# Rows turned and halved by one product, GpSimd's transfers in another order, and three of four gate chunks on VectorE

### What is the reference?

```python
mod = silu(c) @ w_ada + b_ada                      # w_ada is 2048 x 6144
shift, scale, gate = split(mod, 3)
h = rms_norm(x, norm_g) * (1 + scale) + shift
a_q, a_kv, a_gate, a_silu, b_in, b_silu, c_q, c_kv, c_iq, c_ik, c_iw, c_silu = split(h @ w_in)
# A: attention over compressed blocks, top 16 selected blocks, a window of 512, gated
# B: trailing means of 2, 4, 8, 16 rows, times a 128 x 128 matrix for each group
# C: attention over the top 256 (prompt: 128) keys by a relu indexer
mixed = concat(o_a * silu(a_s), o_b * silu(b_s), o_c * silu(c_s))
y = x + gate * (mixed @ w_out)
```

### What was edited?

- Turning a row chunk: the transposition of the own rows now multiplies by a 128 x 64 matrix that adds the two halves, and that of the sample rows by a 128 x 4 one; VectorE's `add_halves` is gone, and ScalarE and VectorE read the bank.
- Gate chunks 8, 9 and 10 are no longer in TensorE's stream. Their 12 MB come as 24 tiles of 512 KB into three buffers, issued by SyncE between tiles of the stream; VectorE multiplies and accumulates them, four operations of 128 x 512 a tile; TensorE sums over the partitions with 24 one-column products (`gate_sum`), at the ends of blocks 2, 3 and 4. Only the last gate chunk stays a product with the silu of c, in units 0 and 1.
- Nine rounds of `sample_top` move from the places that the gate work takes to later ones.
- GpSimd writes the repeated bias after `f_done`, gathers the rest of the pages sooner, loads the bias after row chunk 2, and sends the old window and pool rows near the end.
- The gate is turned to rows once, written to DRAM and read back repeated; the 16 products before w_out are gone, and VectorE multiplies by it straight from the bank, without ScalarE's copy.

```diff
+ADA_CHUNKS = [4 * part + n for n in range(4) for part in range(2)] + [11]
 OUT_ASIDE = [(1, 0), (1, 1)]
+GATE_LOADS = {("row", 0, 0): (3, 4, 5, 6), ("row", 0, 1): (7, 8), ("row", 0, 2): (9, 10), ("row", 1, 0): (11, 12, 13, 14, 15, 16),
+              ("row", 1, 1): (17, 18), ("row", 1, 2): (19,), ("row", 1, 3): (20,), ("kv", 4, 0): (21, 22), ("w1p", 0, 2): (23,)}
+N_GATE = 24
...
-        order += ada(i)
+    order += ada(8)
...
+            def gate_load(m):
+                if m >= 3:
+                    sp.wait_ge(ga_ok, 4 * (m - 2))
+                sp.dma_start(gt[m % 3][:, :], I["gate_tiles"][m // 2][:, 1024 * (m % 2):1024 * (m % 2) + 1024]).then_inc(s_gt[m % 3], 16)
...
+                if order[n] == ("row", 0, 0):
+                    sp.wait_ge(w_used, used("w1", 1, 3))
+                    for m in range(3):
+                        gate_load(m)
                 sp.dma_start(ring[n % NS][:, :], I["stream"][n]).then_inc(w_in[n % NS], 16)
-                if order[n] == ("ada", 11, 3):
-                    sp.wait_ge(sp_ok, 1)
+                for m in GATE_LOADS.get(order[n], ()):
+                    gate_load(m)
+                if order[n] == ("out", 0, 3):
+                    sp.wait_ge(un_s, 1)
                     sp.dma_start(aside[0][:, :], I["stream"][len(order)]).then_inc(w_aside[0], 16)
-                if order[n] == ("out", 0, 3):
                     sp.wait_ge(q_s, NU)
                     sp.dma_start(aside[1][:, :], I["stream"][len(order) + 1]).then_inc(w_aside[1], 16)
...
+            pool.wait_ge(f_done, 1)
+            pool.dma_start(d_rep.rearrange("p (h x) -> p h x", h=12), bass.AP(d_rows.tensor, d_rows.offset + SC0, [[0, NQ], [XL, 12], [1, TXL]])).then_inc(b_rep, 16)
             pool.wait_ge(kv_ev, 1)
             pool.dma_start(O["ikT"], ikT[:, OWN0:TT]).then_inc(ik_sent, 16)
+            pool.wait_ge(kc_ok, 1)
+            pool.wait_ge(vc_ok, 1)
+            for i in range(REST_EARLY, NPG):
+                gather(rest[:, i * 768:(i + 1) * 768], I["pool_rest"], i, s_rest)
             pool.wait_ge(kn_ok, 1)
             pool.dma_start(O["kvT"][KV_OUT.index(("ck", 0))], ckT[:, OWN0:TT]).then_inc(d_out, 16)
-            pool.wait_ge(b_out, 16)
-            pool.dma_start(d_rep.rearrange("p (h x) -> p h x", h=12), bass.AP(d_rows.tensor, d_rows.offset + SC0, [[0, NQ], [XL, 12], [1, TXL]])).then_inc(b_rep, 16)
...
             send(0)
-            pool.wait_ge(kc_ok, 1)
-            pool.wait_ge(vc_ok, 1)
-            for i in range(REST_EARLY, NPG):
-                gather(rest[:, i * 768:(i + 1) * 768], I["pool_rest"], i, s_rest)
             send(1)
             send(2)
-            pool.dma_start(O["win_old"], I["win_rows"]).then_inc(d_out, 16)
-            pool.dma_start(O["pool_old"], I["pool_rows"]).then_inc(d_out, 16)
             pool.wait_ge(ws_ev, 5)
             pool.wait_ge(wkp_ok, 4)
+            send(3)
+            pool.wait_ge(w_used, used("row", 2, 3))
...
-            send(3)
+            send(4)
+            send(5)
...
             send(12)
+            pool.dma_start(O["win_old"], I["win_rows"]).then_inc(d_out, 16)
+            pool.dma_start(O["pool_old"], I["pool_rows"]).then_inc(d_out, 16)
             pool.wait_ge(q_o, NU)
             pool.wait_ge(uo_ps, 1)
             pool.dma_start(xres[:, :], I["x_own"]).then_inc(s_xr, 16)
+            pool.wait_ge(gr_ok, 1)
+            pool.dma_start(bass.AP(d_gate.tensor, d_gate.offset, [[P, KD], [D, 2], [1, P]]), grt[:, :]).then_inc(gd_out, 16)
+            pool.wait_ge(gd_out, 16)
+            pool.dma_start(grow[0:NQ, :], bass.AP(d_gate.tensor, d_gate.offset, [[0, NQ], [1, D]])).then_inc(g_in, 16)
+            pool.dma_start(grow[NQ:NR, :], bass.AP(d_gate.tensor, d_gate.offset + D, [[0, DT], [1, D]])).then_inc(g_in, 16)
...
+            def gate_sum(i):
+                pe.wait_ge(ga_ok, 32 * (i + 1))
+                pe.wait_ge(kn_std, 1)
+                if i:
+                    pe.wait_ge(gt_ev, i)
+                for x in range(4):
+                    for b in range(2):
+                        last = mm(bank[5][:, 2 * x + b:2 * x + b + 1], ga[b][:, x * P:(x + 1) * P], ones[:, 0:1], start=True, stop=True)
+                last.then_inc(gs_ps, 1)
...
             def turn_rows(c):
                 pe.wait_ge(rc_a, c + 1)
+                if c == 0:
+                    pe.wait_ge(kn_std, 1)
+                    pe.wait_ge(os_ok, 1)
+                elif c == BIN + 1:
+                    pe.wait_ge(rt_b, 1)
+                else:
+                    pe.wait_ge(rc_f, split(c - 1))
                 if c == BIN:
                     for x in range(4):
                         last = tr(bank[4][:, x * NB:(x + 1) * NB], qtm[c % 2][0:NB, x * P:(x + 1) * P], con[0:NB, 0:NB])
                     last.then_inc(rt_ps, 1)
                     return
-                if c == 0:
-                    pe.wait_ge(kn_std, 1)
-                elif c == BIN + 1:
-                    pe.wait_ge(rt_b, 1)
-                    pe.wait_ge(kn_std, len(NORMED))
-                else:
-                    pe.wait_ge(rc_z, split(c) - 1)
-                if c == BIN + 2:
-                    pe.wait_ge(pl_m, 1)
                 for x in range(4):
-                    tr(bank[4][:, x * P:(x + 1) * P], qtm[c % 2][:, x * P:(x + 1) * P], ident)
-                for x in range(4):
-                    last = tr(bank[5][:, x * P:(x + 1) * P], qside[:, x * P:(x + 1) * P], ident)
+                    mm(bank[4][:, x * NR:x * NR + NQ], qtm[c % 2][:, x * P:(x + 1) * P], own_sum[:, :], start=True, stop=True)
+                    last = mm(bank[4][:, x * NR + NQ:(x + 1) * NR], qside[:, x * P:(x + 1) * P], con[:, K_SEL:K_SEL + DT], start=True, stop=True)
                 last.then_inc(rt_ps, 1)
...
                 pe.wait_ge(pl_ok, 1)
                 pe.wait_ge(s_wp, 16)
-                pe.wait_ge(rc_z, split(4))
+                pe.wait_ge(kn_std, len(NORMED))
                 for g in range(4):
...
                      (1, 13): [(sample_sum, 0), (sample_dots, 1)], (2, 2): [(sample_sum, 1), (sample_dots, 2)], (2, 6): [(sample_sum, 2), (sample_dots, 3)],
-                     (2, 10): [(sample_sum, 3), (sample_dots, 4)], (2, 14): [(sample_sum, 4)],
-                     (3, 4): [(turn_rows, 0)], (3, 10): [(query_sum, 0)],
-                     (4, 4): [(turn_rows, 1)], (4, 10): [(query_sum, 1)],
+                     (2, 10): [(sample_sum, 3), (sample_dots, 4)], (2, 14): [(sample_sum, 4)], (2, 15): [(gate_sum, 0)],
+                     (3, 4): [(turn_rows, 0)], (3, 10): [(query_sum, 0)], (3, 15): [(gate_sum, 1)],
...
-            def gate_part(n):
-
-                if n < 8:
-                    ada(8 + n // 2, bank[7], range(2 * (n % 2), 2 * (n % 2) + 2))
-
             pe.wait_ge(vt_ev, 4)
-            gate_part(0)
             turn_values(4)
...
-                if u in (0, 2, 4):
-                    gate_sum(8 + u // 2)
+                if u == 3:
+                    last_gate_sum()
...
-                    gate_part(n + 2)
+                if n < 2:
+                    ada(8, bank[7], range(2 * n, 2 * n + 2))
...
+            tr(bank[1][0:32, 0:P], gateT[:, :], ident).then_inc(gr_ps, 1)
...
-            pe.wait_ge(g_ok, 1)
-            for n in range(4):
-                for x in range(4):
-                    last = mm(bank[GATE_BANKS[n]][0:NR, x * P:(x + 1) * P], gates3[:, 4 * n + x, :], ident, start=True, stop=True)
-            last.then_inc(ag_ps, 1)
...
+            def take_gate(i):
+                act.wait_ge(gs_ps, i + 1)
+                act.copy(gateT[:, 8 * i:8 * i + 8], bank[5][:, 0:8]).then_inc(gt_ev, 1)
...
+            act.wait_ge(gr_ps, 1)
+            act.copy(grt[:, :], bank[1][0:32, 0:P]).then_inc(gr_ok, 1)
             for n in range(4):
                 act.wait_ge(w_used, used("out", n, 3))
                 if n:
                     act.wait_ge(oc_ps, n)
                 act.copy(ownS[:, 0:512], bank[2 + n % 2][:, :]).then_inc(oc_a, 1)
-                act.wait_ge(oc_ps, n + 1)
-                act.copy(yrow[:, 512 * n:512 * n + 512], bank[5][0:NR, :]).then_inc(oc_c, 1)
...
+            def gate_halves(a, b):
+                for m in range(a, b):
+                    if m and m % 8 == 0:
+                        v.wait_ge(gs_ps, m // 8)
+                    v.wait_ge(s_gt[m % 3], 16 * (m // 3 + 1))
+                    for y in range(2):
+                        k = 2 * (m % 8) + y
+                        w = gt[m % 3][:, 512 * y:512 * y + 512]
+                        for b_ in range(2):
+                            c = cpad[:, 32 * k + b_:32 * k + b_ + 1]
+                            if k == 0:
+                                V.tensor_scalar(ga[b_][:, :], w, c, None, ALU.mult).then_inc(ga_ok, 1)
+                            else:
+                                v.wait_ge(ga_ok, 4 * m + 2 * y + b_ - 1)
```

(115 more changed lines are left out.)

18 lines of the change are left out of this document (4 added, 14 removed).

### Where does the old version spend its time?

How to read it: one execution, slowest core, us unless ns; L and a number is a source line. 1 busy time by engine, 2 the same in 40 slices (tenths; PEclk the granted TensorE clock), 3 DMA queues, 4 the chain that set the end, 5 groups by cost and what they waited for, 6 DMA issues and landing times.

```text
span 717.5 us, 8046 instructions; the slowest of 8 cores (693.4 to 717.5 us)
## 1 busy us (share of the span) xinstructions
PE 628.3 (88%) x3414; PEld 372.3 (52%) x3414; DVE 329.0 (46%) x510; ACT 95.6 (13%) x214; POOL 80.8 (11%) x110
## 2 busy tenths in 40 slices
PE   4095597899899999959899999999899998599996
PEld 0074464453369855345547885755745733366221
DVE  1242071011020239939896998498751323751111
ACT  2031110000003011000001130110110112321000
POOL 5300071000050040405000000002000000000000
PEclk9999697677888899979999999999999998889999
DMA  8899979979993079996866455384573589862691
GB/s 250 214 298 338 318 226 304 334 248 327 336 330 112 1 102 123 249 263 191 281 186 225 179 180 186 120 309 133 185 274 130 188 281 307 293 235 90 235 321 62
DMA packets 25899, 160.79 MB, mean 224 GB/s; under 512 B 4557, under 2 KB 4733, under 8 KB 9047
## 3 DMA queue, kind: packets, MB, share of 16 engines
q1 hardware_dynamic: 19296, 135.94, 57.1%
q0 software_dynamic: 5680, 23.10, 13.5%
q10 hardware_dynamic: 888, 1.25, 0.7%
HBM read 158.93 MB, written 4.17 MB: 227 GB/s over the span
## 4 chain that ended last, share of the span: by engine, by line
PE 69%; DMA 21%; DVE 5%; POOL 2%; issue 1%; ACT 1%; SPq 0%; DVEq 0%
PE bank L927 25%; DMA ring<-in_stream 19%; PE bank L651 7%; PE bank L887 4%; PE bank L604 4%; PE bank L1098 4%; PE bank L893 2%; PE bank L1104 2%; PE bank L880 2%; POOL raw L495 2%; PE bank L907 2%; PE bank L664 2%; DVE wkp L1531 1%; PE bank L711 1%; DVE st L1530 1%
## 5 line engine op out<-in xcount | busy, mean ns | idle before, releaser
L927 PE MATMUL bank<-hT,ring 128*128 128x258 f32 x832 | 198.3, 393 | 10.2 <-DMA ring<-in_stream 10.2
L927 PEld LDWEIGHTS bank<-hT,ring 128*128 128x128 f32 x832 | 159.4, 195 | 48.2 <-DMA ring<-in_stream 16.2
L651 PE MATMUL bank<-xt,ring 128*128 128x256 f32 x256 | 66.6, 425 | 8.7 <-DMA ring<-in_stream 8.6
L604 PE MATMUL bank<-ring,cpad 128*32 128x512 f32 x384 | 58.2, 695 | 17.8 <-DMA ring<-in_stream 17.8
L1548 DVE MAX8 st<-wrk 16x8 f32<-16x2052 f32 x32 | 73.2, 2288 | 1.1
L1549 DVE MATCH_REPLACE8 wrk<-st,wrk 16x2052 f32<-16x2052 f32 x32 | 72.6, 2269 | 0.0
L651 PEld LDWEIGHTS bank<-xt,ring 128*128 128x128 f32 x256 | 54.7, 216 | 23.6 <-DMA ring<-in_stream 13.6
L887 PE MATMUL bank<-ring,hT 128*64 128x512 f32 x224 | 53.1, 603 | 1.8 <-DMA ring<-in_stream 1.8
L1431 DVE TENSOR_TENSOR modT<-bank,vec 128x8 f32<-128x8 f32 x8 | 1.0, 162 | 83.8 <-PE bank L616 83.8
L887 PEld LDWEIGHTS bank<-ring,hT 128*64 128x64 f32 x224 | 14.0, 136 | 37.0 <-issue 33.4
L604 PEld LDWEIGHTS bank<-ring,cpad 128*32 128x32 f32 x384 | 9.4, 115 | 43.3 <-DMA ring<-in_stream 27.0
(11 more groups left out here) (365 smaller groups left out, 654.2 us busy)
## 6 DMA issues: line engine op xcount, KB each, us to landing
ring<-in_stream SPq DMA_DIRECT2D x123, 1024.0 KB, 9.3
hT<-in_xT SPq DMA_DIRECT2D x4, 1032.0 KB, 14.0
wf<-in_w_first POOLq DMA_DIRECT2D x1, 3808.0 KB, 21.7
aside<-in_stream SPq DMA_DIRECT2D x2, 1024.0 KB, 10.8
bias_repeated<-bias_rows POOLq DMA_DIRECT2D x1, 1728.0 KB, 26.8
bias<-bias_repeated POOLq DMA_DIRECT2D x12, 128.0 KB, 19.6
out_win_old<-in_win_rows POOLq DMA_DIRECT2D x1, 1016.0 KB, 12.9
xres<-in_x_own POOLq DMA_DIRECT2D x1, 544.0 KB, 6.5
```

Source lines behind the costliest of these rows:

```text
L604: last = mm(b[r:r + 32, 0:512], cpad[:, 32 * k:32 * k + 32], w[:, x * 512:(x + 1) * 512], start=(q == 0), stop=(q == 3), tile_position=(0, r))
L651: last = mm(bank[4 + hb][:, p:p + 256], w[:, x * 256 + hb * P:x * 256 + (hb + 1) * P], xt4[:, kv, s, 2 * p:2 * p + 256], start=False, stop ...
L927: last = mm(bank[b0 + f][:, 0:HALF], w[:, k * P:(k + 1) * P], hT3[:, k, halves[f]], start=(k == 0), stop=(k == KD - 1))
```

### What were the times without the change?

| what | value |
|---|---|
| median of the runs | 714.89 us |
| profiled execution, its slowest core | 719.42 us, span 717.5 us |
| TensorE matmul busy | 628.3 us (88%) |
| VectorE busy | 329.0 us (46%) |
| ScalarE / GpSimd busy | 95.6 / 80.8 us |
| DMA | 160.79 MB, mean 224 GB/s |
| chain that ended last | TensorE 69%, DMA 21%, VectorE 5% |
| VectorE idle before L1565 (`add_halves`) | 51.2 us of the whole span |
| VectorE idle before L1484, from 208 us on | 21.1 us |

### Faster or slower?

Run time went up by 5.2%.

The changed kernel took 751.12 us (median of 4 runs, 744.82 to 792.15) against 713.42 us for the kernel before in the same sessions: 1.052 times as long, 95% interval 1.041 to 1.062. The profiled execution took 752.24 us, its slowest core a span of 750.4 us.

A forecast was written before the change was run, and what follows sets the result against it. TensorE was taken to bound the kernel from block 2 to the end, with stalls where the weight stream falls behind. 714.9 - 22 (tail) - 2 (middle) gave about 691 us, range 682 to 704.

The forecast's parts named there:

- VectorE's work fits into its idle time: Middle: VectorE gets 96 operations of 128 x 512, 0.75 us each, 72 us in all, placed in idle time and where search rounds were.
- The first 32 operations fit into 21 us and two gaps: VectorE's wait of 21 us before block 0, 8.1 us before the first key norm, and a like gap before the top search.
- The middle is 2 us shorter: Net of moved search rounds, repeated bias and smaller turns against `gate_sum` held at blocks 3 and 4 and 7 MB queued.
- the unlikely way to a slower end: Blocks 2 to 4: SyncE waits for VectorE's buffers ahead of row tiles, TensorE starves 30 us or more, giving 722 us.
- The tail is 22 us shorter: Mostly behind block 12: 11 + 10 + 3.6 + 0.6 - 3, about 22 us less.
- The twelve tiles fewer: Tail: gate chunks cost TensorE 1.85 us for two tiles, so twelve fewer save 11.1 us.
- the spreading: Tail: the spreading of the gate goes, saving 3.6 us.
- the cost of thinner units: First units: VectorE and ScalarE set the pace where gate tiles had filled TensorE's waits; 3 us given back.
- the copy: One copy at the very end goes, saving about 0.6 us.
- The further 10 us: Tail: the ring, feeding four gate tiles instead of sixteen, no longer leaves TensorE waiting 11.1 us at 587 us; 10 counted.
- 0.04 for slower: Whole kernel: chance given to an end slower by over 2%, against 0.79 for faster by over 2%.

### Why was the prediction wrong?

The forecast was 691 us, with 704 as the upper bound; the changed kernel took 751.12, and 1.052 times the kernel before. The main cause: the 24 loads that bring the moved gate chunks to VectorE land late, and TensorE stops for VectorE in two places (16.5 and 9.6 us, medians over the cores); it is not the work on them. With VectorE doing all 96 operations on rows already on the chip, and no load, the kernel took 717.72 us, 1.000 of before; with the loads in place and all their waits it is 1.052.

- **VectorE's work fits into its idle time: right.** 96 operations of 128 x 512 at 0.75 us had been priced at 72 us. Done without loads, they left the part from block 0 to the first attention unit at 367.9 us (365.8 before), and the sample's search ended in time.
- **The first 32 operations fit into 21 us and two gaps: wrong.** The step counted durations and took the tiles as landed. VectorE runs its program in order, and four tiles stood ahead of the reciprocal that block 0's small products need. Three buffers, and 18.2 us from issue to landing, gave 6 to 7 us of waiting between tiles of 2.7 us of work; TensorE then stood 20.2 us on the slowest core, 14.0 or more on each. "ScalarE/VectorE/GpSimdE queues are strict FIFO", says the Trainium skill, PSUM — Partial Sum Buffer, Engine vs sequencer instructions; the trace agrees: the last gate operation ended at 260.3 us, the reciprocal started at 260.4. What made the tiles late was GpSimd's new order, above all the repeated bias, moved to the same time (34.3 us in flight): with GpSimd's order as before, tiles landed in 7.9 us and TensorE's wait was 1.0 us at most, though the kernel as a whole stayed at 1.043 of before, since blocks 3 to 5 still took 92.2 us (90.7 in the changed kernel, 63.1 before).
- **The middle is 2 us shorter: wrong, and this is the largest miss.** From the first to the last sum of squares of the rows, blocks 3 to 5, it went from 63.1 to 90.7 us. The text had named both parts of it, 7 MB more in SyncE's queue and `gate_sum` held by VectorE, and priced them at nothing net; starving TensorE there by 30 us or more stood only as the unlikely way to a slower end. TensorE stood for 17.4 us there (3.0 before), of it 9.6 for VectorE at `gate_sum` and 6.0 for the stream (2.1 before), and was busy for 71.4 us (59.4 before); with VectorE's work and no loads it was busy for 64.7 us (all medians over the cores). So it did stand, though for half of the 30 us, and longer for VectorE than for row tiles, and some 7 us of the longer busy time came with the loads. The granted clock is a part of that: after 7 us without work it was 0.50 in the next 10, which is 1.2 GHz. VectorE was late since its tiles were: it waited 61.7 us for them, while SyncE, which has one order for row tiles and gate tiles, waited 69.3 us for VectorE to free a buffer. With loads of an eighth of the size and all waits kept, the kernel was 1.025 of before. With full loads that VectorE did not wait for, it was 1.023, part of it a clock of 0.81 on six cores; SyncE still stood 78.0 us for landings in that run, so that the DMA engines and SyncE's order were not told apart. With small loads and without VectorE's waits it was 0.996, and with both causes 1.052.
- **The tail is 22 us shorter: half right.** The twelve tiles fewer, the spreading and the cost of thinner units had been put at 11.1 + 3.6 + 0.6 - 3, or 12.3 us; from the first unit to the last product it went from 117.0 to 105.9 us, 11.1 less. That these sums agree is partly luck: with the chunks back on TensorE, and the spreading and the copy still gone, the tail took 120.4 us, so the 3.6 and 0.6 us did not show, and the chunks alone won 14.5, not 11.1 - 3. The further 10 us were a misreading: the chain's piece of 11.09 us for the stream at 587.5 us is the time in which a tile was on its way, not a wait of TensorE, which had work in the meantime: it was busy for 13.22 of the 15 us from 585 to 600. The waits for the stream in that stretch of the kernel before say the same (575 to 605 us):

```profile
PE bank L604 <- DMA ring<-in_stream: 1.5, 1, 1.5
```

- **The gate through DRAM**, on which the forecast put nothing, took 5.8 us out and 9.5 us back, and VectorE's first copy of the w_out stage stands behind it, so TensorE waited 3.4 us there on the slowest core.
- **Turned rows and GpSimd's order**, both without the moved chunks, leave the steps within 5 us of before (367.7 us from block 0 to the first unit, 365.8 before).

The margin on the slow side failed with the middle: 0.04 for slower rested on a sum in which the loads had no latency.

### What carries over to other kernels?

Work moved to an idle engine is priced by when its operands land, not by how long it runs: multiply the time from issue to landing by the number of tiles, divide by the number of buffers, and compare with the gap, before anything that another engine waits for is put behind it. Here 18.2 us x 4 tiles / 3 buffers is 24 us, by estimate, against the 21.1 us of VectorE's idle time; it is a lower bound, for from the first issue to the end of the last operation it took 41 us (219.2 to 260.3).

What such work costs is read where the busiest engine waits. Here that was mostly the two stops for VectorE, and less the row tiles behind SyncE's waits. Large loads between the tiles of the stream have a price of their own: 12 and 16 us, on the two cores at full clock, when VectorE did not wait for them. In a chain, a DMA piece is a transfer's flight; what it costs is the wait of the engine behind it.

### What did the runs show of the hardware?

In a crowd, the time to land depended more on what else was in flight than on the load's size: beside the repeated bias, 512 KB took 18.2 us and 64 KB 12.4 us (medians of the loads issued in 215 to 262 us of their profiles); with GpSimd's order of before, 512 KB took 7.9 us (205 to 262 us). The Trainium skill, DMA: Bandwidth & Descriptors, Anatomy of one DMA — SWDGE (gpsimd) path, fits one transfer of that path as 2.0 us plus its bytes over 436 GB/s, which by estimate is 3.2 us for 512 KB; the shortest such load in the run with GpSimd's order of before, issued by SyncE, took 3.7 us.

The granted clock of TensorE also sat at about 0.81 for over 100 us on some cores with TensorE mostly busy (in the run with full loads that VectorE did not wait for: six cores, 290 to 420 us). The Trainium skill, TensorE: Matmul & The Clock Gate, Seeing it yourself, states a clock of 13/16 for a whole die when three of its cores run dense products; the level agrees with the trace, the whole die does not, as cores 4 and 5 were at 1.00 there, but for the time after a stop, while 6 and 7 had 0.81. In the kernel before it was the other way round at 214 to 231 us: cores 4 and 5 had 0.81, all others 1.00. What sets it off here stays open. Two cores each also had it in the third step of the run with small coupled loads and of the one with GpSimd's order of before, and the ratios of these three runs hold what it cost.

Left open as well is how the loads' bytes cost time where VectorE does not wait for them: through the DMA engines, or through SyncE, which stood for landings 78.0 us with full loads and 47.1 us with small ones, ahead of row tiles. No run took one of the two away alone.
